# Prompt attention: outputs ahead of the turn on PE, the copy of the turned weights between the two exponentials on ACT

## The chip, the cores and the metric

One core of a Trainium2 chip runs the kernel. The metric is the device time of one execution in microseconds (us). The engines are named as in the profile: PE (TensorE, matmuls; PEld is its weight load), ACT (ScalarE), DVE (VectorE), POOL (GpSimd), SP (the engine that issues most DMAs).

## The reference, cut to what matters

The kernel is one inference step of a two-layer decoder: a state-space layer with its feed-forward block, shared keys and values, then a layer of differential attention with its feed-forward block. It serves a prompt of 1024 tokens and eight sampled tokens. The change lies in the attention of the prompt. There are 8 heads, each with two score maps of head dimension 64 and values of width 128; a block of 128 queries sees the keys up to its own position:

```python
def diff_attention(q, k, v, q_pos, k_pos, lam):
    s = jnp.einsum("bqhcd,bkhcd->bhcqk", q, k) * (HEAD_DIM ** -0.5)
    s = jnp.where(k_pos[None, :] <= q_pos[:, None], s, NEG)
    p = jax.nn.softmax(s, axis=-1)
    w = p[:, :, 0] - lam * p[:, :, 1]
    return jnp.einsum("bhqk,bkhe->bqhe", w, v)
```

All of it is in float32. So each query block needs two score maps, two softmaxes, one mix of them, and the product of the mixed weights with the values.

## The kernel before

The program is written out by hand per engine; semaphores order the engines, and each engine runs its own instructions in the order in which they are written. Prompt attention is 64 steps, v = 0 to 63, eight to a head (`attention_steps`, L362, calls each engine's `step`). Step v belongs to head v // 8; with k = v % 8 it handles the query block that sees n = 8 - k blocks of 128 keys, so a head begins with its widest step (n = 8) and ends with its narrowest (n = 1).

What one step needs, in the order of its data:

- `scores(v, x)` on PE for the two maps x = 0 and 1: four matmuls and two for the mask, into PSUM `pair[x]`. There is one such pair for each map, so that scores(v+1, x) wait until the exponential of step v has read it (semaphore `a_exp`).
- `row_max(v, x)` on DVE (L1330), the negated row maximum.
- the exponential on ACT (L863), one for each map, from PSUM into `prob`, with the row sums.
- the mix on DVE (L1365): the two maps weighted and added, into `wmix` (two buffers), after two small instructions for the weight (`rho`, L1355 and L1360).
- `turn(v)` on PE (L1794): n transposes of 128 x 128 of the mix into `pair[2]`. There is one such pair, so turn(v) waits for the copy of step v - 1 (semaphore `a_wt`).
- `evict(v)` on ACT (L840): the copy of the turned weights from `pair[2]` into `wT` (two buffers). It waits for turn(v) (semaphore `a_tr`).
- `outputs(v)` on PE: 2n matmuls with the values into `bank[6]` or `bank[7]`, after evict(v). In four steps of a head (n = 6 to 3) two transposes of the next head's values follow in the same function (L1782).
- `out(v)` on ACT (L846, L848): copies of these results to SBUF.

The steps are interleaved. In its step v, PE does scores(v+1, 0), scores(v+1, 1), turn(v-1), outputs(v-2). ACT does the two exponentials of step v, then evict(v-2), then out(v-3), and once a head the squares of a finished head. DVE does the row maxima of step v+1 and the mix of step v, and in two steps of a head a sum for the sampled tokens. Beside it SP loads the next head, and POOL multiplies key pages for the sampled tokens (L578).

Of the kernel before, what the change touches and what calls it, by code (L numbers as in the profile page):

```python
# [85 lines left out]
def build(nc, d):  # L86
    ctx = ExitStack()
    with ctx:
# [236 lines left out]
        def by_bank(ap, w):  # L325
            return ap.rearrange("p (g b s) -> p g b s", g=2, s=64)[:, :, 0:w // 64]

        def by_key(ap):
            return ap.rearrange("p (b g s) -> p g b s", g=2, s=64)
# [9 lines left out]
        class Chain:  # L339
# [14 lines left out]
            def step(self, ins):  # L354
                self.add(ins)
                self.sync()

        def has_values(v):

            return v % KT in (2, 3, 4, 5) and v // KT + 1 < NH  # L360

        def attention_steps(eng, step):  # L362


            for v in range(NH * KT):
                step(v, v // KT, KT - 1 - v % KT)
# [224 lines left out]
        def _(act):  # L591
# [243 lines left out]
            def evict(v):  # L835
                act.wait_ge(a_tr, v + 1)
                if v >= 2:
                    act.wait_ge(a_o, v - 1)
                n = (KT - v % KT) * P
                a.activation(wT[:, v % 2, 0:n], pair[2][:, 0:n], ACT.Copy).then_inc(a_wt, 1)  # L840

            def out(v):
                act.wait_ge(a_o, v + 1)
                if has_values(v):
                    j, par = 2 * (v % KT) - 4, (v // KT + 1) % 2
                    a.activation(vtok[:, par, j:j + 2, :], bank[6 + v % 2][:, P:3 * P].rearrange("p (b e) -> p b e", b=2),  # L846
                                 ACT.Copy).then_inc(a_v, 1)
                a.activation(O[:, v // KT, KT - 1 - v % KT, :], bank[6 + v % 2][:, 0:P], ACT.Copy).then_inc(a_oc, 1)  # L848

            def out_squares(h):  # L850
                act.wait_ge(a_oc, KT * h + KT)
                if h:
                    act.wait_ge(a_rd, h)
                a.activation(osq[:], O[:, h], ACT.Square).then_inc(a_sq, 1)

            def step(v, h, i):
                w = (i + 1) * 64
                at = KT * h + i
                for x in range(2):
                    act.wait_ge(a_max, v * 2 + (x + 1))  # L860
                    if v >= 2:
                        act.wait_ge(a_mix, v - 1)
                    a.activation(by_key(prob[:, v % 2, x, 0:2 * w]), by_bank(pair[x][:], w), ACT.Exp, bias=nmx[:, v % 2, x:x + 1],  # L863
                                 accum_out=sums[:, x, at:at + 1]).then_inc(a_exp, 1)
                if v >= 2:
                    evict(v - 2)
                if v >= 3:
                    out(v - 3)
                if h and v % KT == 2:
                    out_squares(h - 1)  # L870
                if v == 53:
                    rms(0, 48, 1)

            def rms(first, last, summed):

                act.wait_ge(on_sum, summed)
                a.activation(orst[:, first:last], oss[:, first:last], ACT.Sqrt).then_inc(on_std, 1)

            v_rows()
            attention_steps(act, step)  # L880
            evict(62)
            evict(63)
# [581 lines left out]
        def _(pe):  # L1464
            t_ = nc.tensor

            def mm(out, lhsT, rhs, start, stop):
                return t_.matmul(out, lhsT, rhs, start=start, stop=stop)  # L1468
# [282 lines left out]
            def scores(v, x):  # L1751

                h, i = v // KT, KT - 1 - v % KT
                par = h % 2
                if v % KT == 0:
                    pe.wait_ge(hd_in[par], 144 * (h // 2 + 1))
                if v:
                    pe.wait_ge(a_exp, v * 2 + (x - 1))
                w = (i + 1) * 64
                for g in range(2):  # L1760
                    rows = slice(64 * g, 64 * g + 64)
                    mm(bank[2 * x + g][:, 0:w], qd[rows, par, x, i * P:(i + 1) * P], kh[rows, par, x, 0:w], True, False)
                for g in range(2):
                    rows = slice(64 * g, 64 * g + 64)
                    last = mm(bank[2 * x + g][:, w - 64:w], identb[rows, :], maskb[rows, :], False, True)
                last.then_inc(a_s, 1)

            def outputs(v):

                h, i = v // KT, KT - 1 - v % KT  # L1770
                pe.wait_ge(a_wt, v + 1)
                pe.wait_ge(a_v, 4 * h + 1)
                if v >= 2:
                    pe.wait_ge(a_oc, v - 1)
                for kb in range(i + 1):
                    last = mm(bank[6 + v % 2][:, 0:P], wT[:, v % 2, kb * P:(kb + 1) * P],
                              vtok[:, h % 2, kb, :], kb == 0, kb == i)
                if has_values(v):
                    pe.wait_ge(hd_in[(h + 1) % 2], 144 * ((h + 1) // 2 + 1))
                    for j in range(2):  # L1780
                        kb = 2 * (v % KT) - 4 + j
                        last = t_.transpose(bank[6 + v % 2][:, (j + 1) * P:(j + 2) * P], vT[:, (h + 1) % 2, kb * P:(kb + 1) * P],  # L1782
                                            ident[:])
                last.then_inc(a_o, 1)

            def turn(v):

                pe.wait_ge(a_mix, v + 1)
                if v:
                    pe.wait_ge(a_wt, v)  # L1790
                else:
                    pe.wait_ge(a_v, 1)
                for kb in range(KT - v % KT):
                    last = t_.transpose(pair[2][:, kb * P:(kb + 1) * P], wmix[:, v % 2, kb * P:(kb + 1) * P],  # L1794
                                        ident[:])
                last.then_inc(a_tr, 1)

            def step(v, h, i):
                if v + 1 < NH * KT:
                    scores(v + 1, 0)  # L1800
                    scores(v + 1, 1)
                if v >= 1:
                    turn(v - 1)
                if v >= 2:
                    outputs(v - 2)


            pe.wait_ge(kv_evicted, 9 * KT)
# [2 lines left out]
            scores(0, 1)  # L1811
            pe.wait_ge(d_qrow, 1)
            attention_steps(pe, step)
            turn(63)
            outputs(62)
            outputs(63)


# [191 lines left out]
```

## Time and profile before

| | us |
|---|---|
| median of 3 runs (lowest 2677.59, highest 2679.63) | 2679.04 |
| profiled execution | 2677.24 |
| its span, first to last instruction | 2675.4 |
| PE busy in the span (92%) | 2464.6 |
| DVE busy (44%) | 1172.8 |
| ACT busy (21%) | 562.7 |
| POOL busy (26%) | 685.9 |

The prompt attention lies between about 1495 and 1741 us of the span. Busy shares over the whole span are averages over stages with different limits; most of the span is dense matmuls of the projections and the feed-forward blocks. In a timeline a row with xN stands for N instructions merged, the time in brackets is how long the engine idled before, and the name behind it is what ended that. The end of a matmul is modelled.

### The profile page before, as it was taken

How to read it: one execution, taken by the hardware profiler on the slowest of the kernel's cores; microseconds unless marked ns; L12 is line 12 of the kernel's file. 1: busy time of each engine (PE TensorE's matmuls, PEld its weight loads, DVE VectorE, ACT ScalarE, POOL GpSimd, SP SyncE). 2: the span in 40 equal slices, each digit the busy share in tenths (PEclk: the TensorE clock that was granted, in tenths of full speed). 3: DMA queues.
4: the chain of work that ended last, by engine and by line, in shares of the span. 5: the costliest groups of instructions: out<-in, count | busy, mean ns of one | idle time of the engine just before them, and what ended most of it. 6: DMA issues, size and time to landing. Idle time of an engine off the chain costs nothing.

```text
span 2675.4 us, 41079 instructions
## 1 busy us (share of the span) xinstructions
PE 2464.6 (92%) x16668; PEld 2388.1 (89%) x16668; DVE 1172.8 (44%) x1994; ACT 562.7 (21%) x1165; POOL 685.9 (26%) x389
## 2 busy tenths in 40 slices
PE   5746998999999999989999699889999999999997
PEld 5746998999999999989999466669899999999997
DVE  7993225233333333383041588833633333333337
ACT  4423114100000000031021477621310000000002
POOL 0003332333333332223232111313233333333330
PEclk9977999999999999999999899889999999999998
DMA  3244111111111111112221655341111111111101
GB/s 104 36 114 161 48 48 32 48 48 48 48 48 42 46 48 45 43 39 87 95 95 64 149 121 121 98 145 48 32 48 48 48 48 48 48 48 45 44 24 64
DMA packets 87234, 174.78 MB, mean 65 GB/s; under 512 B 33946, under 2 KB 49818, under 8 KB 87074
## 3 DMA queue, kind: packets, MB, share of 16 engines
q1 hardware_dynamic: 83330, 158.65, 19.9%
q10 hardware_dynamic: 3744, 13.74, 1.5%
q8 instruction: 131, 2.15, 0.3%
q14 instruction: 29, 0.24, 0.0%
HBM read 148.54 MB, written 21.46 MB: 64 GB/s over the span
## 4 chain that ended last, share of the span: by engine, by line
PE 82%; DVE 10%; issue 3%; SPq 2%; ACT 1%; DMA 1%; DVEq 0%; ACTq 0%
PE pair L1468 80%; DVE act_lo L933 1%; DVE wmix L1365 1%; PE pair L1794 1%; DVE nmx L1330 1%; DVE rho L1360 1%; DVE acc L933 1%; DVE tmp L961 1%; DVE tw L933 1%; DVE Vp L1172 0%; SPq L375 0%; DVE H L933 0%; DVE Vp L933 0%; SPq L422 0%; SPq L438 0%
## 5 line engine op out<-in xcount | busy, mean ns | idle before, releaser
L1468 PE MATMUL pair<-act_hi,w_hi 128*128 128x344 f32 x3264 | 1050.4, 322 | 35.9 <-DVE act_lo L933 33.7
L1468 PE MATMUL pair<-act_hi,w_lo 128*128 128x344 f32 x3264 | 1045.9, 320 | 0.0
L1468 PE MATMUL pair<-act_lo,w_hi 128*128 128x344 f32 x3264 | 1045.6, 320 | 0.0
L1468 PEld LDWEIGHTS pair<-act_hi,w_hi 128*128 128x128 f32 x3264 | 618.4, 189 | 37.3 <-DVE act_lo L933 25.1
L544 POOL CAST w_hi<-w_raw 128x1024 fp32r<-128x1024 f32 x180 | 195.7, 1087 | 1671.1 <-PE pair L1468 778.3
L1468 PEld LDWEIGHTS pair<-act_hi,w_lo 128*128 128x128 f32 x3264 | 617.6, 189 | 0.0
L1468 PEld LDWEIGHTS pair<-act_lo,w_hi 128*128 128x128 f32 x3264 | 616.5, 189 | 0.0
L547 POOL TENSOR_TENSOR w_lo<-w_raw,w_hi 128x1024 fp32r<-128x1024 f32 x180 | 433.6, 2409 | 32.5 <-POOL w_hi L544 32.5
L933 DVE TENSOR_TENSOR tmp<-gate,pair 128x344 f32<-128x344 f32 x132 | 67.7, 513 | 736.8 <-ACT gate L754 736.8
L933 DVE TENSOR_TENSOR X<-X,pair 128x344 f32<-128x344 f32 x552 | 270.5, 509 | 201.1 <-PE pair L1468 201.0
L1468 PE MATMUL pair<-hid_lo,w_hi 128*128 128x344 f32 x1056 | 338.7, 321 | 0.0
L1468 PE MATMUL pair<-hid_hi,w_lo 128*128 128x344 f32 x1056 | 338.3, 320 | 0.0
L1468 PE MATMUL pair<-hid_hi,w_hi 128*128 128x344 f32 x1056 | 337.9, 320 | 0.0
L754 ACT ACTIVATE gate<-pair 128x344 f32<-128x344 f32 x132 | 60.3, 457 | 1175.3 <-PE pair L1468 1175.3
L1468 PEld LDWEIGHTS pair<-hid_hi,w_hi 128*128 128x128 f32 x1056 | 198.9, 188 | 0.0
L1468 PEld LDWEIGHTS pair<-hid_lo,w_hi 128*128 128x128 f32 x1056 | 198.8, 188 | 0.0
L1468 PEld LDWEIGHTS pair<-hid_hi,w_lo 128*128 128x128 f32 x1056 | 198.3, 188 | 0.0
L933 DVE TENSOR_TENSOR hid_lo<-tmp,hid_hi 128x344 fp32r<-128x344 f32 x132 | 164.7, 1248 | 73.7 <-ACT hid_hi L756 73.7
L1330 DVE TENSOR_REDUCE nmx<-pair 128x1 f32<-128x896 f32 (+7 forms) x128 | 95.3, 750 | 49.6 <-PE pair L1468 49.3
L1468 PE MATMUL pair<-kh,qd 64*128 64x64 f32 (+7 forms) x512 | 95.5, 472 | 16.1 <-ACT prob L863 14.5
L863 ACT ACTIVATE prob<-pair,nmx 128x896 f32<-128x896 f32 (+7 forms) x128 | 94.0, 738 | 65.4 <-DVE nmx L1330 64.6
L578 POOL TENSOR_TENSOR kpg<-kpg,qb 128x1024 f32<-128x1024 f32 x16 | 40.9, 2570 | 218.4 <-DMA kpg<-cache_k 218.4
(237 smaller groups left out, 1864.2 us busy)
## 6 DMA issues: line engine op xcount, KB each, us to landing
w_raw<-w SPq DMA_DIRECT2D x180, 512.0 KB, 3.3
qd<-qt SPq DMA_DIRECT2D x32, 256.0 KB, 6.7
kpg<-cache_k SPq DMA_DIRECT2D x16, 512.0 KB, 5.1
vpg<-cache_v SPq DMA_DIRECT2D x16, 512.0 KB, 4.2
ublk<-x_b SPq DMA_DIRECT2D x8, 576.0 KB, 8.4
X<-x_t SPq DMA_DIRECT2D x3, 1376.0 KB, 9.6
vt<-stage ACTq DMA_DIRECT2D x8, 516.0 KB, 5.0
y_t<-Y SPq DMA_DIRECT2D x3, 1376.0 KB, 5.7
```

Of the source, the lines that this page charges most:

```text
L544: g.tensor_copy(w_hi[:, r, :], w_raw[:, r, :]).then_inc(w_hi_done, 1)
L547: g.tensor_tensor(w_lo[:, r, :], w_raw[:, r, :], w_hi[:, r, :].bitcast(F32), ALU.subtract).then_inc(w_split, 1)
L578: g.tensor_tensor(kpg[:, j, :], kpg[:, j, :], qb[:, par, :], ALU.mult).then_inc(d_mul, 1)
L754: a.activation(gate[:, n, :], bank[2 * n][:, 0:CW], ACT.Silu).then_inc(gu_silu, 1)
L863: a.activation(by_key(prob[:, v % 2, x, 0:2 * w]), by_bank(pair[x][:], w), ACT.Exp, bias=nmx[:, v % 2, x:x + 1], accum_out=sums[:, x, at:a ...
L933: return v_.tensor_tensor(out, a, b, op)
L961: return v_.scalar_tensor_tensor(out, view(X[:, k, cols]), gains[:, g, k:k + 1], view(R[:, cols]), ALU.mult, ALU.mult)
L1330: v_.tensor_reduce(nmx[:, v % 2, x:x + 1], pair[x].rearrange("p (g n) -> p g n", g=2)[:, :, 0:w], axis=AXY, op=ALU.max, negate=True).then_ ...
L1360: v_.scalar_tensor_tensor(rho[:, v % 2, :], sums[:, 1, at:at + 1], neglam, rho[:, v % 2, :], ALU.mult, ALU.mult).then_inc(a_rho, 1)
L1365: v_.scalar_tensor_tensor(wmix[:, v % 2, 0:2 * w], prob[:, v % 2, 0, 0:2 * w], rho[:, v % 2, :], prob[:, v % 2, 1, 0:2 * w], ALU.mult, ALU ...
L1468: return t_.matmul(out, lhsT, rhs, start=start, stop=stop)
L1794: last = t_.transpose(pair[2][:, kb * P:(kb + 1) * P], wmix[:, v % 2, kb * P:(kb + 1) * P], ident[:])
```

## The change

On ACT, `evict(v - 2)` moves from behind the two exponentials of step v to between them. On PE, `outputs(v - 2)` moves ahead of `turn(v - 1)` in each step, and after the last step outputs(62) ahead of turn(63). The instructions and all their waits are otherwise as before.

```diff
@@ ACT, step(v, h, i)
                 for x in range(2):
                     act.wait_ge(a_max, v * 2 + (x + 1))
...
                     a.activation(by_key(prob[:, v % 2, x, 0:2 * w]), by_bank(pair[x][:], w), ACT.Exp, bias=nmx[:, v % 2, x:x + 1],
                                  accum_out=sums[:, x, at:at + 1]).then_inc(a_exp, 1)
-                if v >= 2:
-                    evict(v - 2)
+                    if x == 0 and v >= 2:
+                        evict(v - 2)
                 if v >= 3:
                     out(v - 3)
@@ PE, step(v, h, i)
                 if v + 1 < NH * KT:
                     scores(v + 1, 0)
                     scores(v + 1, 1)
+                if v >= 2:
+                    outputs(v - 2)
                 if v >= 1:
                     turn(v - 1)
-                if v >= 2:
-                    outputs(v - 2)
@@ PE, after the last step
             attention_steps(pe, step)
+            outputs(62)
             turn(63)
-            outputs(62)
             outputs(63)
```

## Rows read from the trace of the kernel before

**Rows 1.** The page: its span.
```profile
span 2675.4 us, 41079 instructions
```

**Rows 2.** Busy time by stretch: length, PE, PEld, DVE, ACT, POOL, clock, DMA share, GB/s.
```profile
1620.00:1650.00 30.00, 26.13 (x217) 19.51 (x218) 26.06 (x45) 20.81 (x53) 6.83 (x3) 1.00 0.58 128
```

**Rows 3.** Waits of 1497 to 1741 us: us in total, times, longest.
```profile
PE pair L1794 <- DVE wmix L1365: 15.7, 10, 3.5
PE pair L1468 <- ACT prob L863: 14.5, 32, 1.5
...
ACT wT L840 <- PE pair L1794: 0.7, 2, 0.5
```

**Rows 4.** Timeline of PE in the fifth head, from the turn of K0.
```profile
1620.55 1.09 PE L1794 MATMUL pair<-ident,wmix 128*128 128x128 f32 x8 [1.07 <-DVE wmix L1365]
...
1622.44 0.81 PE L1468 MATMUL pair<-kh,qd 64*128 64x320 f32 x4 [0.57 <-ACT prob L863]
...
1623.36 0.81 PE L1468 MATMUL pair<-kh,qd 64*128 64x320 f32 x4
...
1624.37 0.95 PE L1794 MATMUL pair<-ident,wmix 128*128 128x128 f32 x7 [0.17 <-ACT wT L840]
...
1627.04 0.70 PE L1468 MATMUL pair<-kh,qd 64*128 64x256 f32 x4
...
1627.60 0.68 PE L1468 MATMUL pair<-kh,qd 64*128 64x256 f32 x4
...
1628.24 0.87 PE L1794 MATMUL pair<-ident,wmix 128*128 128x128 f32 x6
1628.96 1.73 PE L1468 MATMUL pair<-vtok,wT 128*128 128x128 f32 x14
...
1636.56 0.44 PE L1468 MATMUL pair<-kh,qd 64*128 64x64 f32 x4
...
1636.86 0.42 PE L1468 MATMUL pair<-kh,qd 64*128 64x64 f32 x4
...
1638.83 1.13 PE L1468 MATMUL pair<-kh,qd 64*128 64x512 f32 x4
```

**Rows 5.** Timeline of PE and ACT at the stage's end.
```profile
1738.18 0.41 PE L1794 MATMUL pair<-ident,wmix 128*128 128x128 f32 x2
...
1738.62 0.38 ACT L840 ACTIVATE wT<-pair 128x256 f32<-128x256 f32 x1 [0.18 <-PE pair L1794]
```

**Rows 6.** Timeline of ACT in step K2 of the fifth head.
```profile
1621.39 0.90 ACT L863 ACTIVATE prob<-pair,nmx 128x768 f32<-128x768 f32 x1 [2.58 <-DVE nmx L1330]
...
1622.32 0.90 ACT L863 ACTIVATE prob<-pair,nmx 128x768 f32<-128x768 f32 x1
...
1623.21 1.01 ACT L840 ACTIVATE wT<-pair 128x1024 f32<-128x1024 f32 x1
...
1624.11 0.28 ACT L848 ACTIVATE O<-pair 128x128 f32<-128x128 f32 x1
```

**Rows 7.** Groups of ACT instructions by shape in the stage: busy us, mean ns, idle before.
```profile
L863 ACT ACTIVATE prob<-pair,nmx 128x640 f32<-128x640 f32 x16 | 12.5, 785 | 3.6 <-DVE nmx L1330 3.5
...
L863 ACT ACTIVATE prob<-pair,nmx 128x256 f32<-128x256 f32 x16 | 7.5, 472 | 2.2 <-DVE nmx L1330 2.2
...
L840 ACT ACTIVATE wT<-pair 128x896 f32<-128x896 f32 x8 | 7.3, 910 | 0.0
...
L840 ACT ACTIVATE wT<-pair 128x512 f32<-128x512 f32 x8 | 4.8, 597 | 0.0
```

**Rows 8.** Timeline of PE in the last two heads, and one stretch with its clock.
```profile
1700.26 0.44 PE L1468 MATMUL pair<-kh,qd 64*128 64x64 f32 x4 [1.37 <-ACT prob L863]
...
1721.82 1.16 PE L1794 MATMUL pair<-ident,wmix 128*128 128x128 f32 x7 [2.06 <-DVE wmix L1365]
1722.77 3.45 PE L1468 MATMUL pair<-vtok,wT 128*128 128x128 f32 x16
...
1703.00:1704.00 1.00, 1.00 (x6) 0.67 (x6) 0.65 (x2) 0.32 (x2) 0.00 (x0) 0.50 0.00 0
```

## The prediction

> **What bounds the kernel now.** I read the page first: one core, a span of 2675.4 us [rows 1], and TensorE (PE) busy for most of it, so that the shares of the whole kernel don't tell where this change acts. The diff touches only the eight heads of prompt attention, so the next view is the busy time by stretch. The stage runs from about 1495 to 1741 us; a 30 us piece of its middle has PE at 26.1, VectorE (DVE) at 26.1 and ScalarE (ACT) at 20.8 us, with the clock at its full level [rows 2]. No engine is full, so order and waits decide. The list of waits over the stage says which: PE idles 15.7 us ahead of the turn (L1794) for the mix of DVE, ten times, at most 3.5 us; it idles 14.5 us for exponentials; and the copy of the turned weights (L840) waited for its turn only twice, 0.7 us in all [rows 3]. That last row matters most: today the turn is always long done when ACT comes to copy it.
>
> Then the timeline of one head, step by step. I write K0 to K7 for the steps of a head; step Kk handles n = 8 - k key blocks. During steps K2 to K6 PE runs without a stall: scores of the next step (two calls), turn of the step before, outputs of the step before that, and again [rows 4]. There PE is the bound, and every stall put into it lengthens the span one for one. Around K0 and K1 the row maxima, exponentials and the mix form the chain, and PE waits there anyway.
>
> **The change, part by part.** Nothing is added or removed: the same matmuls, copies and exponentials run, no DMA moves and no queue of SP or POOL is passed. Two orders change, and with them two waits.
>
> *ACT.* In step v the copy of turn(v-2) now stands between the two exponentials. It waits for turn(v-2), and behind it in ACT's order stands exp(v,1). For that wait scores(v+1,1) on PE, which needs the PSUM pair that exp(v,1) reads, and everything behind it on PE.
>
> *PE.* In step v-1 turn(v-2) now comes last, after outputs(v-3). So the next thing on PE after turn(v-2) is scores(v+1,0), and then scores(v+1,1).
>
> Together they close a loop that was open before: PE ends turn(v-2); ACT copies it; ACT does exp(v,1); only then can PE start scores(v+1,1). Beside these two ACT instructions PE has nothing but scores(v+1,0). Its length, from the start of scores(v+1,0):
>
> - A turn ends 0.15 us after the next PE work has started: 1628.24 + 0.87 = 1629.11 against 1628.96 [rows 4]. A copy that waits for a turn starts 0.03 us after its end: 1738.18 + 0.41 = 1738.59 against 1738.62 [rows 5].
> - The copy takes e, but the next ACT instruction starts 0.11 us before it ends (1623.21 + 1.01 = 1624.22 against 1624.11) [rows 6].
> - exp takes x, and PE starts the scores 0.15 us after it: 1621.39 + 0.90 = 1622.29 against 1622.44 [rows 4, 6].
>
> So scores(v+1,1) starts e + x + 0.22 us after scores(v+1,0). Without a stall it starts s after it. In K3, with e of seven blocks (0.91), x of five (0.785) [rows 7] and s = 1627.60 - 1627.04 = 0.56 [rows 4]: 0.91 + 0.785 + 0.22 - 0.56 = 1.35 us of PE stall. In K6, with e of four blocks (0.597), x of two (0.472) [rows 7] and s = 1636.86 - 1636.56 = 0.30 [rows 4]: 0.99 us. K4 and K5 lie between, so the four steps cost 4 x (1.35 + 0.99) / 2 = 4.7 us a head. The upper bound of this term drops the overlap of 0.11 (5.1); the lower one has the copy wholly covered, which leaves x + 0.22 - s, 0.44 in K3 and 0.39 in K6, 1.7 us a head. I take 4.7, since no row shows ACT copying while the turn still runs.
>
> K2 is apart, since ACT is busy there. exp(K2,1) starts at 1622.32 [rows 6]. In its place comes the copy of K0 (1.01 us; its turn ended at 1620.55 + 1.09 = 1621.64 [rows 4], so no wait), and exp(K2,1) starts at 1623.22. PE then starts scores(K3,1) at 1623.22 + 0.90 + 0.15 = 1624.27 instead of 1623.36: 0.91 later. The turn of K1 no longer waits 0.17 us for that copy [rows 4]. Net +0.74 us.
>
> K7 costs nothing: its copy (three blocks), exp (one block) and 0.22 make about 1.1 us, and the scores beside it are the longest of all, 1.13 us [rows 4]; without that cover it would be 0.8 us more. K0 and K1 copy two blocks and one, so exp(v,1) moves back by some 0.2 us each. I take nothing, because the mix of K0 on DVE is what PE waits for next, up to 3.5 us [rows 3]; uncovered they cost 0.4 us a head.
>
> What the change gives: outputs(v-2) run while PE would wait for the mix. In most heads that wait stands ahead of the turn of K0, and the outputs that now go first are those of the last, one-block step, which only moves an idle piece: PE next waits 0.57 us for exp(K2,0) at 1622.44 [rows 4]. Only in the last head does the wait stand ahead of the turn of K1, 2.06 us [rows 8], with eight-block outputs to fill it: -2.1 us, and there the 0.74 of K2 is hidden behind the late mix.
>
> Sum: seven heads x (4.7 + 0.74) = 38.1, last head 4.7 - 2.1 = 2.6, together +40.7 us. The profiled execution took 2677.24 us (span 2675.4 [rows 1] and 1.8 around it), so 2718; the median of the runs shown, 2679.04, lies 1.8 above that execution, so 2720.
>
> **The rivals.**
>
> *The clock falls as well.* PE will stall 1.0 to 1.35 us in each of the steps K3 to K6, which now take (1638.83 - 1627.04) / 4 = 2.9 us [rows 4]. For it: after one idle piece of 1.37 us at 1700.26 the granted clock went from full to half (1.2 GHz) within the next four microseconds [rows 8]. Against: the piece with PE busy 26.1 of 30 us, which holds several waits of about a microsecond, kept the full clock [rows 2]. At the low level 16 output matmuls took 3.45 us [rows 8], 0.216 each, against 1.73 / 14 = 0.124 [rows 4]: 1.74 times. From 1623.36 to 1638.83 PE works 15.5 us, of which some 13.8 stay on the new loop (less four s of 0.56 to 0.30); at half clock that is 10 us more a head. A third of the stage so: +27, 2747. All of it: +80, 2800.
> The Trainium skill (TensorE: Matmul & The Clock Gate, section "HAM oscillation — how this bites in real kernels") warns only of idle gaps longer than any stall computed here. By it this rival would have no chance and the sum would stay at 2720; the fall after 1.37 us differs from it, and the measurement decides.
>
> *The loop stays open.* If turn(v-2) were done well before ACT reaches its copy, only the queueing on ACT would count, the 0.74 us of K2: 7 x 0.74 = 5, 2684. It speaks for it that the copy hardly ever waits now [rows 3]; against it, that the turn now ends the PE step, where outputs of up to 2 us have moved in front of it.
>
> *Faster.* The 15.7 us that PE idles for the mix [rows 3] are filled by outputs: 2679 - 16 = 2663. It decides from the point where the copy is over before the row maximum of exp(v,1) arrives, so that the copy delays nothing. For it: the wait is real, and in the last head it is filled. Against: in K3 to K6 there is no such wait to fill [rows 4], and in K0 what follows waits for an exponential that the reordering does not hasten.
>
> **How the numbers follow.** A difference below 0.2% (5 us) can't be told from none. The loop as summed: 0.73, from 2704 (each of its 32 stalls 0.5 us shorter, towards the lower bound) to 2727 (5.1 a head, and 0.4 for K0 and K1). The loop with a lower clock: 0.20, 2727 to 2800. The loop open: 0.04, half of it within 0.2%. Faster: 0.03. So the predicted time is 2720, the range 2704 to 2750, and slower has 0.95, same 0.02, faster 0.03.
>
> **What would show it.** Right: ACT's copy (L840) waits for the turn (L1794) in K3 to K6 of every head, tens of microseconds in all instead of 0.7; PE's wait for the exponentials, ahead of the second scores call, grows from 14.5 us [rows 3] to about 50; the stretch of a head from scores(K3) to the scores of the next K0 grows from 16.4 us (1622.44 to 1638.83 [rows 4]) to about 22; the waits for the mix shrink. Wrong: no wait at L840, or PE without stalls in K3 to K6, or a stage outside 1495 to 1741 that moves. A lower granted clock in the stage with matmuls of 0.2 us and more is the first rival.

## The result, and the profile after

The changed kernel takes 2717.11 us (median of 4 runs, 2711.72 to 2723.39) where the kernel before, run beside it, takes 2678.35 (2677.59 to 2679.63): 38.8 us more, a ratio of 1.0145 [1.0117, 1.0173]. Forecast were 2720 and +40.7. The profiled execution is the longest of the four, 2723.39 us.

The page after shows the longer span with the same number of instructions as in [rows 1]: nothing was added.

```profile
span 2721.6 us, 41079 instructions
```

The waits of the attention stage, 1490 to 1790 us after (total, times, longest), beside [rows 3]:

```profile
ACT wT L840 <- PE pair L1794: 74.5, 38, 4.1
PE pair L1468 <- ACT prob L863: 53.4, 82, 1.4
...
PE pair L1794 <- DVE wmix L1365: 7.3, 5, 3.0
```

The first two are the two halves of the loop: ACT's copy, which waited 0.7 us in all, now waits 74.5 for its turn, and PE's wait for exponentials has gone from 14.5 to 53.4 us. The third shrank from 15.7 to 7.3.

PE in the third head after, from the turn of K0 to the next K0, beside [rows 4] (start, duration, engine, line, operation, tiles, count; in brackets the idle time ahead and what ended it):

```profile
1573.81 1.04 PE L1794 MATMUL pair<-ident,wmix 128*128 128x128 f32 x8
1574.82 0.81 PE L1468 MATMUL pair<-kh,qd 64*128 64x320 f32 x4
...
1576.84 0.81 PE L1468 MATMUL pair<-kh,qd 64*128 64x320 f32 x4 [1.19 <-ACT prob L863]
1577.61 2.05 PE L1468 MATMUL pair<-vtok,wT 128*128 128x128 f32 x16
1579.50 0.93 PE L1794 MATMUL pair<-ident,wmix 128*128 128x128 f32 x7
1580.36 0.70 PE L1468 MATMUL pair<-kh,qd 64*128 64x256 f32 x4
...
1582.21 0.70 PE L1468 MATMUL pair<-kh,qd 64*128 64x256 f32 x4 [1.12 <-ACT prob L863]
...
1593.62 0.44 PE L1468 MATMUL pair<-kh,qd 64*128 64x64 f32 x4
...
1594.83 0.44 PE L1468 MATMUL pair<-kh,qd 64*128 64x64 f32 x4 [0.75 <-ACT prob L863]
...
1596.87 1.13 PE L1468 MATMUL pair<-kh,qd 64*128 64x512 f32 x4
```

The two score calls of a step, back to back before, now stand apart: 1.85 us from the first to the second in K3 (1580.36 to 1582.21), 1.21 in K6. And ACT beside it in step K3 (1580.46 to 1582.07):

```profile
1580.46 0.92 ACT L840 ACTIVATE wT<-pair 128x896 f32<-128x896 f32 x1 [0.33 <-PE pair L1794]
1581.28 0.79 ACT L863 ACTIVATE prob<-pair,nmx 128x640 f32<-128x640 f32 x1
```

The loop reads straight off the two fences. The turn ends at 1579.50 + 0.93 = 1580.43, the copy starts 0.03 later, the exponential behind it ends at 1582.07, PE starts at 1582.21.

Head by head, from the first score call of K0 to the next (the last head to the end of its last copy to `O`), the lengths were (us) 29.1, 29.0, 28.6, 29.0, 28.6, 28.9, 35.9 and 37.3 before, and are 33.7, 34.6, 32.75, 32.7, 36.9, 38.3, 39.4 and 40.0 after. The seventh and eighth before and the fifth to the seventh after hold stretches at a low granted clock, the eighth after only its first 0.6 us. The heads grew by 4.6, 5.6, 4.15, 3.7, 8.3, 9.4, 3.5 and 2.7, some 42 us in all. So the even 5.44 a head of the forecast shows in the second head at most. Why is what most of the experiments are about. The spans of the two profiled executions differ by 46.2; the other 4 us lie ahead of the stage and behind it, where the executions profiled here differ by as much whatever the kernel (the stage starts between 1492.9 and 1496.1 us, and 934.9 to 937.5 follow its last output matmul).

### The profile page after: what moved, and what is told of

It is laid out like the page before. It is cut to its first block, busy times and chain, and to the rows that moved or that the text cites. A ratio compares the mean times of both kernels' runs of the same rounds, so it can differ in the third digit from the quotient of the medians.

```text
span 2721.6 us, 41079 instructions
## 1 busy us (share of the span) xinstructions
PE 2480.8 (91%) x16668; PEld 2394.1 (88%) x16668; DVE 1177.7 (43%) x1994; ACT 560.8 (21%) x1165; POOL 685.2 (25%) x389
## 4 chain that ended last, share of the span: by engine, by line
PE 80%; DVE 10%; issue 4%; ACT 2%; SPq 2%; DMA 1%; DVEq 0%; ACTq 0%
PE pair L1468 78%; DVE act_lo L933 1%; DVE wmix L1365 1%; ACT prob L863 1%; DVE nmx L1330 1%; PE pair L1794 1%; DVE acc L933 1%; DVE tmp L961 1%; DVE tw L933 0%; SPq L375 0%; DVE Vp L1172 0%; DVE H L933 0%; DVE Vp L933 0%; DVE rho L1360 0%; SPq L422 0%
## 5 line engine op out<-in xcount | busy, mean ns | idle before, releaser
L1468 PE MATMUL pair<-kh,qd 64*128 64x64 f32 (+7 forms) x512 | 102.6, 480 | 53.4 <-ACT prob L863 53.4
L1468 PEld LDWEIGHTS pair<-kh,qd 64*128 64x128 f32 x512 | 40.4, 192 | 88.7 <-ACT prob L863 77.3
L578 POOL TENSOR_TENSOR kpg<-kpg,qb 128x1024 f32<-128x1024 f32 x16 | 40.2, 2521 | 258.2 <-DMA kpg<-cache_k 258.0
```

Source lines behind the costliest of these rows:

```text
L578: g.tensor_tensor(kpg[:, j, :], kpg[:, j, :], qb[:, par, :], ALU.mult).then_inc(d_mul, 1)
```

## The experiments

Each is compared with the kernel before on the same chip. The theory: the loop PE turn, ACT copy, ACT exponential, PE scores costs what was summed. The rivals: one of the two reorderings pays for it alone; or the low clock does.

**ACT's half alone**, PE's order left as it was:

```
-                if v >= 2:
-                    evict(v - 2)
+                    if x == 0 and v >= 2:
+                        evict(v - 2)
```

> The ACT half of the change alone: the copy of turn(v-2) between the two exponentials, PE in the old order (turn ahead of outputs). Theory (the loop needs both halves): the turn of the step before is followed on PE by outputs of 0.9 to 2 us, so it is over by the time ACT has done the first exponential; only K2 (0.9 us later, less 0.17) and K3 (about 0.3 us) pay for the place in the queue: about 1 us a head, 2684 us (2676 to 2690), and the copy L840 waits for the turn less than 5 us in all. Rival (standing in front of the second exponential costs by itself, whatever the turn does): most of the change's 39 us, 2705 or more.

Measured: 2687.20 against 2676.29 (2685.1 to 2690.24; 2668.47 to 2684.17), ratio 1.0043 [1.0027, 1.0059], +11 us. The copy hardly waits for its turn (1490 to 1790 us):

```profile
ACT wT L840 <- PE pair L1794: 3.5, 9, 0.8
```

**PE's half alone**, ACT's order left as it was:

```
+                if v >= 2:
+                    outputs(v - 2)
                 if v >= 1:
                     turn(v - 1)
-                if v >= 2:
-                    outputs(v - 2)
```

> The PE half alone: outputs(v-2) ahead of turn(v-1), the copy behind both exponentials as before. Theory (the loop needs both halves): the second exponential no longer waits for the turn, so the loop is turn, copy, outputs, with both score calls of PE beside it: e + 0.23 us against 1.2 (K3) to 0.7 (K6), at most 0.15 us a step: 2680 us (2674 to 2686); PE waits for the copy L840 a few us in all, and the waits for the mix (15.7 us before) shrink below 10. Rival (the later turn delays mix, copy and buffers by itself): 2700 or more.

Measured: 2682.91 against the same 2676.29 (2676.99 to 2688.42), ratio 1.0023 [1.0011, 1.0034], +6.6 us. Its waits:

```profile
ACT wT L840 <- PE pair L1794: 29.9, 34, 1.5
...
PEld pair L1468 <- ACT wT L840: 11.5, 40, 0.8
...
PE pair L1794 <- DVE wmix L1365: 9.6, 8, 3.1
```

The copy waits here too, 29.9 us, but the second exponential stands ahead of it, so PE gets its scores away. The weight loads of the outputs wait 11.5 us for the copy, more than the few us expected. What follows: +11 and +7 alone, +39 together. Neither half makes the loss; the closed loop does.

**The copy made twice as long, in the changed kernel**, by a second copy of the same pair into an unused tile; and, as a control, the same in the kernel before:

```
+                a.activation(spare[:, 0:n], pair[2][:, 0:n], ACT.Copy)
```

> The changed kernel with each copy of turned weights done twice (the first into an unused place), so that e is about doubled and nothing else changes. Theory (the copy lies wholly on the loop): each head gets longer by the sum of e - 0.11 over K2 to K7, 3.9 us, with K0 and K1 up to 4.3: 31 to 34 us over the changed kernel's 2712 to 2722, so 2743 to 2756. Rival (the stall comes from the order of waits, ACT has room): less than 8 us over it.

> The kernel before with each copy done twice, as the control: here the copy should mostly lie beside PE's work. Theory: only K2 (ACT is busy there, about 0.9 us) and K3 (0.4 us) notice: 2687 us (2680 to 2692), a quarter of what the same doubling costs in the changed kernel. Rival (the copy lay on the path already before the change): 2705 or more.

Measured: in the changed kernel 2781.62 (2767.71 to 2790.64), ratio 1.0405 [1.038, 1.0429]; in the kernel before 2686.83 (2684.48 to 2690.52), ratio 1.0042 [1.0024, 1.006]. The control came as expected, the other 25 us above its bound: +65 over the changed kernel instead of 31 to 34. PE in K3 of a head with the copy twice:

```profile
1633.95 0.70 PE L1470 MATMUL pair<-kh,qd 64*128 64x256 f32 x4
...
1636.61 0.70 PE L1470 MATMUL pair<-kh,qd 64*128 64x256 f32 x4 [1.93 <-ACT prob L865]
```

From first to second call 2.66 us against 1.85: +0.81, and e - 0.11 is 0.80. So a copy on the loop costs its length, as the formula has it, and off the loop (the control) all of them together cost 11 us. But the sum over the loop left some 30 us unaccounted for. The mean granted clock of the runs was 0.950 to 0.959 against 0.965 to 0.968: the rival of the lower clock was back, and had to be separated.

**POOL's multiply held back, in the kernel before and in the changed one.** Before the clock, the unequal heads. Of those without a low clock the third and fourth grew least, and they meet POOL's multiply of cache keys (L578) differently. VectorE's work ahead of the mix and POOL in the fifth head of the kernel before:

```profile
1617.27 1.90 DVE L1360 SCALAR_TENSOR_TENSOR rho<-sums,lamt,rho 128x1 f32<-128x1 f32 x1
1619.21 1.28 DVE L1365 SCALAR_TENSOR_TENSOR wmix<-prob,rho 128x1024 f32<-128x1024 f32 x1
...
1616.81 2.35 POOL L578 TENSOR_TENSOR kpg<-kpg,qb 128x1024 f32<-128x1024 f32 x1 [22.67 <-DMA kpg<-cache_k]
```

A VectorE instruction on one column takes 1.90 us and ends at 1619.17, when POOL's multiply ends (1616.81 + 2.35 = 1619.16); beside no multiply it takes 0.21. In other heads the mix itself is caught:

```profile
1646.08 3.27 DVE L1365 SCALAR_TENSOR_TENSOR wmix<-prob,rho 128x1024 f32<-128x1024 f32 x1
...
1645.87 5.68 POOL L578 TENSOR_TENSOR kpg<-kpg,qb 128x1024 f32<-128x1024 f32 x2 [23.17 <-DMA kpg<-cache_k]
```

The second row holds two multiplies; the first ends at 1648.26, and the mix 1.09 us later, at 1649.35.

In the third and fourth head after, the multiply starts when the mix of K0 is nearly done (1572.57; the mix runs from 1571.59 to 1572.87), and PE loses nothing by it.

The edit lets the multiply wait for a later step of the head, the same in both kernels (the last head left free; POOL's loop over the sampled tokens is written out for it):

```
+            for b in range(NS):
+                for j in range(NPG):
...
+                    if b < NS - 1:
+                        pool.wait_ge(a_mix, KT * b + 3 + j)
                     settle(pool)
```

> The kernel before, with POOL's two key multiplies of a head (2.35 us each) held until the mix of K2 and the mix of K3 are done, instead of starting when their DMA lands, during K0 or K1; the last head as before. Open is why a head without low clock grew by 4.2 us and not by the 5.4 of the sum. Theory A (in the kernel before POOL holds up the mix of K0 in nearly every head; in the changed kernel it comes later and misses it in some): the mix of K0 ends 1.5 us earlier in six or seven heads, 2666 us (2660 to 2671 where before has 2677). Rival B (POOL's place does not matter, the stalls are smaller than summed): no change, within 4 us of before.

> The changed kernel with the same hold of POOL's multiplies. Theory A: only the heads in which the mix of K0 still met POOL gain (1.9 us each, some three of them), so 2707 (2700 to 2714), and the distance to the kernel before with the same hold is 41 us (36 to 47), the sum as predicted. Rival B: the distance stays what it is without the hold, 33 to 39, with both times unchanged.

Measured: the kernel before 2660.45 against 2676.76 (2660.01 to 2662.87), ratio 0.9934 [0.9918, 0.9949]; the changed kernel 2706.16 (2705.41 to 2706.78), ratio 1.0104 [1.0083, 1.0126]. Apart: 45.7 us, expected 41 (36 to 47). The second to the sixth head are now alike, 26.88 us each in the one and 32.74 in the other, and the mix of K0 takes 1.28 us in each of the first seven. One head of each, PE, the kernel before first:

```profile
1604.70 1.13 PE L1466 MATMUL pair<-kh,qd 64*128 64x512 f32 x4
...
1615.19 0.81 PE L1466 MATMUL pair<-kh,qd 64*128 64x320 f32 x4
1616.11 0.81 PE L1466 MATMUL pair<-kh,qd 64*128 64x320 f32 x4
...
1619.79 0.70 PE L1466 MATMUL pair<-kh,qd 64*128 64x256 f32 x4
...
1623.37 0.59 PE L1466 MATMUL pair<-kh,qd 64*128 64x192 f32 x4
```

```profile
1627.03 1.13 PE L1466 MATMUL pair<-kh,qd 64*128 64x512 f32 x4
...
1637.72 0.81 PE L1466 MATMUL pair<-kh,qd 64*128 64x320 f32 x4
...
1639.74 0.81 PE L1466 MATMUL pair<-kh,qd 64*128 64x320 f32 x4 [1.19 <-ACT prob L861]
...
1643.26 0.70 PE L1466 MATMUL pair<-kh,qd 64*128 64x256 f32 x4
...
1645.11 0.70 PE L1466 MATMUL pair<-kh,qd 64*128 64x256 f32 x4 [1.12 <-ACT prob L861]
...
1648.18 0.60 PE L1466 MATMUL pair<-kh,qd 64*128 64x192 f32 x4
...
1659.76 1.13 PE L1466 MATMUL pair<-kh,qd 64*128 64x512 f32 x4
```

Up to the scores of K3 the head is 10.49 us in the one and 10.69 in the other (+0.20), through step K2 4.60 and 5.54 (+0.94), and from there to its end 11.79 and 16.50 (+4.71): 5.85 in all. And with every one of these stalls the clock of the changed kernel stays at its full level through the first seven heads, from 1500 us on (columns as in [rows 2]; so do the other 30 us pieces from 1500 to 1740):

```profile
1620.00:1650.00 30.00, 23.89 (x190) 16.78 (x191) 21.80 (x40) 20.03 (x52) 4.56 (x2) 1.00 0.54 123
```

So the stalls of the changed loop alone don't lower the clock. (The last head, where POOL was left free, has a low stretch from 1740.6 to 1747.4, behind a wait of 2.82 us for the mix.)

**The stalls of the changed kernel filled with useless transposes** (POOL's multiply where it was):

```
                     scores(v + 1, 0)
+                    for _ in range((3, 3, 8, 7, 6, 5, 4, 0)[v % KT]):
+                        t_.transpose(bank[6 + v % 2][:, 3 * P:4 * P], ident[:], ident[:])
                     scores(v + 1, 1)
```

> The changed kernel with 3 to 8 useless transposes (0.107 us each, into an unused part of a bank) put on PE between the two score calls of K0 to K6, where it waits for the exponential anyway; they last less than that wait. Nothing else changes. If part of the 39 us is the granted clock, which falls at K0 to K2 of the later heads: the lower clock goes from these heads, all runs lie at 2709 to 2713 and none at 2722, with a mean clock of 0.968 or more. Rival (the lower clock has other causes, or the transposes get in the way): the same spread of 2712 to 2723, or slower.

Measured: 2724.26 (2719.7 to 2726.79), ratio 1.017 [1.015, 1.0189]; a miss: no faster than the changed kernel. The median lies 7 us above it, but the intervals overlap (1.0117 to 1.0173 there), so slower is not shown either. PE's wait for exponentials, 53.4 us, is mostly filled. The clock falls all the same, after the mix of K0 that POOL holds up in the fourth head:

```profile
PE pair L1468 <- ACT prob L863: 15.2, 48, 1.4
```

```profile
1609.99 1.49 PE L1794 MATMUL pair<-ident,wmix 128*128 128x128 f32 x8 [2.96 <-DVE wmix L1365]
...
1604.20 4.65 POOL L578 TENSOR_TENSOR kpg<-kpg,qb 128x1024 f32<-128x1024 f32 x2 [28.45 <-DMA kpg<-cache_k]
```

The low stretch follows, 0.66 from 1608 to 1616. It is so in the heads where this wait was 2.37 us or more (the fourth, seventh and eighth). Where it was 0.99 us or less, the filled kernel kept the full clock. In the changed kernel itself there are four falls. One follows a wait of 2.97 us for the mix, in the sixth head. Waits for the mix of 0.89 and 1.02 us, with the loop's stalls behind them, were enough in the fifth and seventh head, and one of 1.04 in the second was not. The fourth fall, at 1741.5, follows no mix. Ahead of it PE waits 1.39 us for an exponential, since ACT computes a square root for the finished heads once, in the seventh, and loads tables twice for it:

```profile
1738.10 1.28 ACT L863 ACT_TABLE_LOAD   x1
...
1740.01 0.44 PE L1468 MATMUL pair<-kh,qd 64*128 64x64 f32 x4 [1.39 <-ACT prob L863]
```

The same wait left the clock full in the filled kernel (1.38 us at 1740.88) and in the changed one with POOL held back:

```profile
1723.45 0.44 PE L1466 MATMUL pair<-kh,qd 64*128 64x64 f32 x4 [1.39 <-ACT prob L861]
```

So in that kernel each fall has a wait ahead of it that is not one of the loop's. The loop's stalls alone brought none; behind a short hold-up they seem to add to it, but none of the short waits brings a fall every time. What puts the four runs of the changed kernel into two pairs, near 2712 and near 2722, and this one with the upper pair, was not separated.

**Copy twice and POOL held back, without and with filled stalls.** If a lower clock made the 30 us that the third experiment could not account for, filling the waits takes them away and leaves the loop's own sum:

```
+                a.activation(spare[:, 0:n], pair[2][:, 0:n], ACT.Copy)
...
+                        pool.wait_ge(a_mix, KT * b + 3 + j)
...
+                    for _ in range((6, 5, 17, 15, 13, 11, 9, 2)[v % KT]):
+                        t_.transpose(bank[6 + v % 2][:, 3 * P:4 * P], ident[:], ident[:])
```

(The first run has the first two edits, the second all three.)

> The changed kernel with each copy done twice and POOL's multiplies held. Open is why doubling the copy cost some 65 us over the changed kernel where the loop gives 31 to 34. The stalls of its steps are longer as computed (2.66 us from the first to the second score call in K3 where the changed kernel has 1.85), so the rest should be the clock. Theory (stalls of 1.7 to 2.1 us a step let the granted clock fall, those of 1.0 to 1.3 do not): 2706 + 33 + a good part of the remaining 30, so 2755 to 2775, with a mean clock of 0.95 to 0.96. Rival (the rest was POOL's multiplies meeting the mix): 2739 (2736 to 2744), clock 0.968 or more.

> The kernel of the run above, with 2 to 17 useless transposes (0.107 us each) between the two score calls of each step, shorter than the wait there. Theory (the rest is the clock, and it falls because PE idles in the loop): the clock stays at its full level in the stage up to the last head, 2739 (2734 to 2746), the sum of the loop alone. Rival (the clock falls whatever PE does in these waits, or the transposes get in the way): within 6 us of the run above, or slower.

Measured: without filling 2764.13 (2761.81 to 2773.02), ratio 1.0322 [1.0305, 1.0339]; filled, with more work in it, 2736.97 (2734.89 to 2739.37), ratio 1.0227 [1.0209, 1.0244]. Two 30 us pieces of each, without filling first:

```profile
1590.00:1620.00 30.00, 21.80 (x146) 18.13 (x145) 13.99 (x29) 15.95 (x38) 4.71 (x2) 0.78 0.26 46
1620.00:1650.00 30.00, 23.89 (x141) 16.44 (x139) 17.21 (x29) 18.01 (x40) 4.71 (x2) 0.82 0.54 123
```

```profile
1590.00:1620.00 30.00, 29.45 (x237) 21.96 (x237) 20.36 (x38) 19.95 (x52) 2.37 (x1) 1.00 0.43 100
1620.00:1650.00 30.00, 29.41 (x242) 22.76 (x240) 17.87 (x34) 19.17 (x50) 4.72 (x2) 1.00 0.31 86
```

Filled, the clock is full from 1497 us to the end of the stage, and the kernel stands 30.8 us above the changed kernel with POOL held back, 4.17 a head in the second to the sixth: the second copy on the loop, as summed. The other 27 us of the unfilled one went when its waits were filled and the clock with that stayed full: they are the lower clock. So the loop of the third experiment was right, and the clock came on top. The remaining 7 of its 65 us (58 with POOL held back) were not separated.

## Why the prediction was right

The mechanism, term by term.

- *The loop.* Start of scores(v+1,0) to scores(v+1,1) was to be e + x + 0.22: 1.915 in K3, 1.85 measured; 1.29 in K6, 1.21 measured. Each is about 0.07 shorter, because the turn ends 0.07 us after the next start (1580.43 against 1580.36) and not 0.15. In stalls: 1.29 for 1.35 and 0.91 for 0.99. The step as a whole grew by what was forecast all the same: K3 with POOL held back takes 3.58 us in the kernel before (1619.79 to 1623.37) and 4.92 in the changed one (1643.26 to 1648.18), +1.34; the missing 0.06 is spent in the rest of the step, where outputs now stand ahead of the turn. The four steps cost 4.71 us a head, where 4.7 was forecast. That this is one loop, and not two separate delays, is shown by the two halves: +11 and +7, against +39.
- *K2.* +0.74 forecast, +0.94 measured with POOL held back. I credited 0.17 for a wait of the turn that would go.
- *K0 and K1.* Taken at nothing because the mix would cover them; 0.20 measured up to the scores of K3, K7 of the head before included. I had named 0.4 uncovered.
- *The waits for the mix.* The forecast read only the last head as having its wait ahead of the turn of K1. The third has one too, 1.82 us before (1566.74), and in the first head it stands ahead of the turn of K2 (1.09 us).
- *Together*, 5.85 a head against 5.44, and 45.7 us between the two kernels with POOL held back. That comparison is the nearest to what was summed.
- *The last head* was to grow by 2.6 and grew by 2.7 (37.3 to 40.0). That is luck: before, it holds two low stretches of 3.4 us (from 1715.7 and from 1722.5) and the end of a third, after only the first 0.6 us of one. In the two kernels with POOL held back, where this head was left free, it grew by 4.9, with 6.8 us or more at the low level in both.
- *The signs.* The four were: copies waiting tens of us (74.5); the wait for exponentials near 50 (53.4); scores(K3) to the next K0 near 22 us (1574.82 to 1596.87, 22.05); shorter mix waits (15.7 to 7.3). All are there.

So the mechanism is right, but that 2717 lies so near 2720 is in part luck: the total came out through errors of opposite sign. The forecast took POOL's place for fixed. Heads of another length meet the multiply elsewhere. The second to the sixth head of the kernel before are held up by it for some 2 us (28.6 to 29.0 against 26.88 with POOL held back). The third and fourth head after are not, and are as long as with POOL held back (32.75 and 32.7 against 32.74). So they grew by 4.2 and 3.7 us instead of 5.85. The fifth to the seventh are held up and have low stretches of the clock besides, which goes with the 8.3 and 9.4 of the fifth and sixth; the seventh had both before as well. The sixth:

```profile
1679.38 1.37 PE L1794 MATMUL pair<-ident,wmix 128*128 128x128 f32 x8 [2.97 <-DVE wmix L1365]
...
1673.60 4.65 POOL L578 TENSOR_TENSOR kpg<-kpg,qb 128x1024 f32<-128x1024 f32 x2 [31.08 <-DMA kpg<-cache_k]
```

```profile
1570.00:1600.00 30.00, 24.41 (x202) 18.18 (x199) 23.66 (x41) 18.29 (x47) 4.87 (x2) 1.00 0.52 104
1640.00:1650.00 10.00, 8.33 (x43) 6.39 (x43) 6.45 (x11) 4.79 (x9) 2.51 (x1) 0.66 0.72 142
1660.00:1690.00 30.00, 22.51 (x149) 15.10 (x149) 22.46 (x34) 16.81 (x44) 4.65 (x2) 0.89 0.55 124
```

The first fence: PE waits 2.97 us for a mix that POOL holds up. The second, three stretches of the changed kernel: the third head has all the loop's stalls and the full clock; two later ones have 0.66 and 0.89. With POOL held back the runs of the changed kernel spread over 1.4 us, and over 11.7 as it is.

So of the rivals: *the clock falls as well* happened in part, but not by its own mechanism. It had the stalls of the loop lower the clock; with those alone the clock stays full, and three of the four falls follow a held-up mix. The idle piece of 1.37 us at 1700.26 that spoke for it is the wait behind ACT's table loads, which was followed by a fall in some kernels here and not in others. The sum was 2720 without it. What the low stretches cost in the changed kernel was not measured by itself. *The loop stays open* (2684) and *faster* (2663) are out: the waits for the mix did shrink by 8.4 us, and the loop took five times that.

## What to carry to other kernels

When a copy or another hand-off is moved ahead of work on its engine, follow the chain through both engines until it comes back to where it began; if it closes, its length, and not the busy time of any engine, is the step. Two reorderings that cost little alone can close such a loop between them, so cost them together. And before a change is costed, look for work of a free-running engine (here POOL's multiply) that happens to fall on the path: it moves when the period changes. Pinning it gained 16 us in the kernel before and 11 in the changed one. The kernel before with POOL held back, 2660.45 us, beats both.

## What the runs showed of the hardware

**VectorE beside POOL.** A VectorE instruction with two inputs that starts while POOL's multiply runs does not get through before the multiply ends: one column took 1.90 us instead of 0.21 and ended 0.01 behind the multiply, the mix took 3.27 instead of 1.28 and ended 1.09 behind it. It works the other way too: a multiply that started 0.17 us into a mix (1590.64) took 3.32 us instead of 2.35. The prediction has POOL only as untouched by the change.

```profile
1590.81 3.32 POOL L578 TENSOR_TENSOR kpg<-kpg,qb 128x1024 f32<-128x1024 f32 x1 [0.23 <-DMA kpg<-cache_k]
```

By the Trainium skill (GPSIMD Engine Reference, section "1. Specifications") POOL shares its SBUF interfaces with VectorE, with contention for VectorE instructions with two SBUF inputs. The trace agrees: 2.0 us for the mix.

**The clock.** With POOL held back, stalls of up to 1.2 us in each step left the granted clock of the changed kernel at its full level, 2.4 GHz, from 1500 us to the end of the seventh head. With the copy twice and waits of 1.7 to 2.1 us in several steps of each head, it was at 0.78 and 0.82 over 30 us, so half the level for much of the time. Two rows of PE there, the second at that level:

```profile
1592.66 0.99 PE L1468 MATMUL pair<-kh,qd 64*128 64x320 f32 x4 [2.10 <-ACT prob L863]
1593.63 3.44 PE L1468 MATMUL pair<-vtok,wT 128*128 128x128 f32 x16
```

The same sixteen output matmuls take 2.05 us in the third head of the changed kernel.
The Trainium skill (TensorE: Matmul & The Clock Gate, section "HAM oscillation — how this bites in real kernels") ties the fall to idle gaps longer than any of these. This case's fall after waits of at most 2.1 us, and its going away when they were filled, differ from what that section says, and the measurement decides.
